# Router logits with the weights stationary and a folding product, and the shared expert's products in finer pieces between the routing's steps

## The diff under test

The logits are now made with the router's 64 columns of a block stationary and all 256 tokens moving; even blocks are summed in partitions 0 to 63 of a bank and odd blocks in 64 to 127. VectorE copies this to the new tile logT, and a product with a constant matrix (fold, two identities above each other) adds the halves and turns them, so that tokens are on partitions as before, now in bank 6. One group of turned rows lies between the two. The shared expert's eight blocks are issued in pieces of 3, 1, 1 and 3 between the routing's small products, where it was 4, 2 and 2. The first gather goes ahead of the turn of the shared hidden on TensorE; on VectorE the rests of the turned rows and the first picks, and on ScalarE the first copy of gathered tokens, change places accordingly.

```diff
--- before.py
+++ after.py
@@ -227,12 +227,13 @@
         ada_mix = sb("ada_mix", [2, 512])
         identr = sb("identr", [P], fp32r)
         negr = sb("negr", [P], fp32r)
-        consts = sb("consts", [4 * P + 64 + EXTRA + 6 + 2 * E + 2])
+        consts = sb("consts", [4 * P + 64 + EXTRA + 6 + 2 * E + 2 + E])
         ident, tri, neg, ones = (consts[:, P * i:P * i + P] for i in range(4))
-        lt8, iota, sel4, sel2, tie_row, cap_row, tie_col, number = (
+        lt8, iota, sel4, sel2, tie_row, cap_row, tie_col, number, fold = (
             consts[:, 4 * P + at:4 * P + at + n] for at, n in (
                 (0, 64), (64, EXTRA), (64 + EXTRA, 4), (68 + EXTRA, 2), (70 + EXTRA, E), (70 + EXTRA + E, E),
-                (70 + EXTRA + 2 * E, 1), (71 + EXTRA + 2 * E, 1)))
+                (70 + EXTRA + 2 * E, 1), (71 + EXTRA + 2 * E, 1),
+                (72 + EXTRA + 2 * E, E)))
         gates = sb("gates", [D])
         modc = sb("modc", [2, 2, KD])
         lbs = sb("lbs", [L, HG_H])
@@ -299,6 +300,7 @@
         cmp_ = sb("cmp", [2, TT * 64], stack=route)
         gm = sb("gm", [2, TT, 8], stack=route)
         t8 = sb("t8", [TT, 8], stack=route)
+        logT = sb("logT", [T], stack=route)
         route.close()
         yhi = sb("yhi", [D], fp32r, moe)
         ylo = sb("ylo", [D], fp32r, moe)
@@ -795,8 +797,8 @@
                 for i in range(2):
                     A(gates[:, 512 * i:512 * i + 512], pb[6 + i][:, :], ACT.Copy).then_inc(S["gates_f"], 1)
                 modulated(1, h2T, pb[0:4], S["h2_chunks"], S["h2_ready"])
-                act.wait_ge(S["logits"], 1)
-                A(sc[:, :, :], pb[7][:, 0:TT * E], ACT.Sigmoid).then_inc(S["scores"], 1)
+                act.wait_ge(S["logits"], 3)
+                A(sc[:, :, :], pb[6][:, 0:TT * E], ACT.Sigmoid).then_inc(S["scores"], 1)
 
                 for j in range(4):
                     act.wait_ge(S["rows_turned"], j + 1)
@@ -806,9 +808,9 @@
                 wait_pe_unit(act, l, U_MOE + 1)
                 silu_gate(0)
                 silu_gate(1)
+                tokens(0, 0, 0)
                 act.wait_ge(S["h_turned"], 1)
                 A(hidT[:, :, :], pb[4][:, :].rearrange("p (t c) -> p t c", t=TT), ACT.Copy).then_inc(S["hid_ready"], 1)
-                tokens(0, 0, 0)
                 tokens(1, 0, 1)
 
                 def pair_step(j, q, first=False):
@@ -1341,6 +1343,8 @@
                 for t in range(TT):
                     normed(t, xn2, S["ss_ffn"], S["xn2_ready"])
                 modulated(1, h2T, pb[0:4], S["h2_chunks"], S["h2_ready"])
+                dve.wait_ge(S["logits"], 1)
+                V.tensor_copy(logT[:, :], pb[7][:, 0:T]).then_inc(S["logits"], 1)
                 dve.wait_ge(S["gates_f"], 2)
                 dve.wait_ge(S["scores"], 1)
                 link(V.tensor_tensor(sel[:, :, :], sc[:, :, :], bcast(rbias[:, :], 1, TT), ALU.add))
@@ -1371,11 +1375,14 @@
                 own(V.tensor_tensor(scored, chosen, sc[:, :, :], ALU.mult), S["chosen"], 2)
                 link(V.tensor_reduce(wsum[:, 0, :], scored, AXL.X, ALU.add))
                 link(V.reciprocal(wsum[:, 1, :], wsum[:, 0, :]))
-                for j in range(4):
-                    cols = slice(512 * (j % 2), 512 * (j % 2) + 512)
-                    dve.wait_ge(S["xt_ready"], j + 1)
-                    V.tensor_tensor(xtlo[:, j // 2, cols], pb[j][:, :], xthi[:, j // 2, cols].bitcast(fp32),
-                                    ALU.subtract).then_inc(S["xt_rest"], 1)
+
+                def rows_rest(js):
+                    for j in js:
+                        cols = slice(512 * (j % 2), 512 * (j % 2) + 512)
+                        dve.wait_ge(S["xt_ready"], j + 1)
+                        V.tensor_tensor(xtlo[:, j // 2, cols], pb[j][:, :], xthi[:, j // 2, cols].bitcast(fp32),
+                                        ALU.subtract).then_inc(S["xt_rest"], 1)
+
                 dve.wait_ge(S["placed"], 1)
                 link(V.tensor_copy(key_col[:, 0:1], pb[7][:, E:E + 1]))
                 link(V.scalar_tensor_tensor(key[:, 0, :], pb[7][:, 0:E], float(E), tie_row, ALU.mult, ALU.add))
@@ -1383,6 +1390,7 @@
                 link(V.tensor_scalar(key[:, 1, :], key[:, 0, :], key_col[:, 1:2], None, ALU.is_gt))
                 link(V.tensor_reduce(key_col[:, 2:3], key[:, 1, :], AXL.X, ALU.add))
                 own(V.tensor_scalar(perm[:, :], iota[:, 0:E], key_col[:, 2:3], None, ALU.is_equal), S["chosen"], 3)
+                rows_rest((0, 1))
                 dve.wait_ge(S["placed"], 2)
                 own(V.tensor_copy(chosen_s[:, :, :], pb[6][:, 0:TT * E].rearrange("p (t e) -> p t e", t=TT)), S["chosen"], 4)
                 own(V.tensor_copy(order_ids[0:1, :], pb[6][0:1, 4 * E:5 * E]), S["chosen"], 5)
@@ -1390,17 +1398,18 @@
                 for t in range(TT):
                     V.tensor_scalar(wts[:, t, 0:E], pb[7][:, E * (TT + t):E * (TT + t) + E], wsum[:, 1, t:t + 1], SCALE, ALU.mult,
                                     ALU.mult).then_inc(S["wts"], 1)
+                rows_rest((2, 3))
 
                 dve.wait_ge(S["placed"], 3)
                 link(V.tensor_tensor(place[:, :, 0:E], pb[7][:, 0:TT * E].rearrange("p (t e) -> p t e", t=TT),
                                      chosen_s[:, :, :], ALU.mult))
                 link(V.tensor_scalar(place[:, :, 0:E], place[:, :, 0:E], -1.0, None, ALU.add))
+                make_pick(0, 0)
+                dve.wait_ge(S["wts"], TT)
+                weigh_pick(0, 0, 0)
                 dve.wait_ge(S["silu_g"], TT)
                 for t in range(TT):
                     V.tensor_tensor(h[:, t, :], sg[:, t, :], pb[4 + t][:, DE:2 * DE], ALU.mult).then_inc(S["h_ready"], 1)
-                make_pick(0, 0)
-                dve.wait_ge(S["wts"], TT)
-                weigh_pick(0, 0, 0)
                 tokens(0, 0, 0)
                 tokens(1, 0, 1)
 
@@ -1909,18 +1918,27 @@
                 pe.wait_ge(S["gates_f"], 2)
                 pe.wait_ge(S["h2_ready"], KD)
                 pe.wait_ge(S["x_mid"], 4)
+                for k in range(KD):
+                    side = slice(E * (k % 2), E * (k % 2) + E)
+                    ins = M(pb[7][side, 0:T], rw[:, k, :], h2T[:, k, :], start=k < 2, stop=k >= KD - 2)
+                ins.then_inc(S["logits"], 1)
+
+                def rows_turn(i):
+                    t, half = divmod(i, 2)
+                    for k in range(4):
+                        ins = TR(pb[2 * t + half][:, P * k:P * k + P], h2T[:, 4 * half + k, chunk(t)], ident[:, :])
+                    ins.then_inc(S["rows_turned"], 1)
+
+                rows_turn(0)
+                pe.wait_ge(S["logits"], 2)
                 for t in range(TT):
-                    for k in range(KD):
-                        ins = M(pb[7][:, E * t:E * t + E], h2T[:, k, chunk(t)], rw[:, k, :], start=k == 0, stop=k == KD - 1)
+                    ins = M(pb[6][:, E * t:E * t + E], logT[:, chunk(t)], fold[:, :], start=True, stop=True)
                 ins.then_inc(S["logits"], 1)
-
-                for t in range(TT):
-                    for half in range(2):
-                        for k in range(4):
-                            ins = TR(pb[2 * t + half][:, P * k:P * k + P], h2T[:, 4 * half + k, chunk(t)], ident[:, :])
-                        ins.then_inc(S["rows_turned"], 1)
-                shared_gate_up(l, 0)
+                for i in range(1, 4):
+                    rows_turn(i)
+                shared_gate_up(l, 0, range(0, 3))
                 pe.wait_ge(S["scores"], 1)
+                pe.wait_ge(S["chosen"], 2)
                 pe.wait_ge(S["chosen"], 2)
                 for t in range(TT):
                     M(pb[7][:, 0:E], ones[:, :], chosen[:, t, :], start=t == 0, stop=t == TT - 1)
@@ -1930,7 +1948,7 @@
                 for t in range(TT):
                     ins = TR(pb[6][:, P * t:P * t + P], both[:, t, :, :].rearrange("p i e -> p (i e)"), ident[:, :])
                 ins.then_inc(S["placed"], 1)
-                shared_gate_up(l, 1, range(0, 2))
+                shared_gate_up(l, 0, range(3, 4))
                 pe.wait_ge(S["chosen"], 3)
                 pe.wait_ge(S["xt_ready"], 5)
                 for part in range(2):
@@ -1941,19 +1959,20 @@
                 M(pb[6][0:1, 4 * E:5 * E], number[0:E, :], perm[0:E, :], start=True, stop=True)
                 M(pb[6][:, 5 * E:6 * E], key_col[0:E, 0:1].broadcast_to([E, P]), perm[0:E, :], start=True,
                   stop=True).then_inc(S["placed"], 1)
-                shared_gate_up(l, 1, range(2, 4))
+                shared_gate_up(l, 1, range(0, 1))
                 pe.wait_ge(S["chosen"], 4)
                 pe.wait_ge(S["wts"], TT)
                 M(pb[7][:, 0:E], tri[:, :], chosen_s[:, 0, :], start=True, stop=True)
                 M(pb[7][:, E:2 * E], tri[:, :], chosen_s[:, 1, :], start=True, stop=False)
                 M(pb[7][:, E:2 * E], ones[:, :], chosen_s[:, 0, :], start=False, stop=True).then_inc(S["placed"], 1)
```

(6 more changed lines are left out.)

## The program it belongs to

```python
def moe_ffn(h, router_w, router_bias, exp_gate, exp_up, exp_down, sh_gate, sh_up, sh_down):
    scores = sigmoid(tokens @ router_w)                  # 256 x 64
    sel = scores + router_bias
    grp_score = top_k(sel.reshape(n_tok, 8, 8), 2)[0].sum(-1)
    _, top_g = top_k(grp_score, 4)                       # 4 of 8 groups
    _, idx = top_k(where(expert_mask, sel, MASK_SCORE), 8)
    w = take_along_axis(scores, idx, axis=1)
    w = w / sum(w) * 2.5
    routed = sum over the chosen experts of w * swiglu(token, exp_gate[e], exp_up[e], exp_down[e])
    shared = swiglu(tokens, sh_gate, sh_up, sh_down)     # 1024 -> 256 -> 1024
    return routed + shared
```

## Baseline

| what | value |
|---|---|
| median of 3 runs | 1763.2 us (1755.47 to 1766.01) |
| profiled execution: its time, its span | 1763.34 us, 1761.5 us |
| TensorE matmul busy | 1601.3 us (91%) |
| VectorE busy | 529.2 us (30%) |
| ScalarE busy | 368.3 us (21%) |
| DMA, mean over the span | 300 GB/s |
| chain that ended last | PE 73%, DMA 14%, DVE 7%, ACT 3%, issue 2% |

### Its profile

The page is one execution under the profiler, slowest core; times in us unless marked ns, Lnnn a source line. Parts: engine busy times, 40 slices in busy tenths (PEclk is TensorE's granted clock), DMA queues, the critical chain, the costliest instruction groups (busy, mean ns, idle before and its releaser), DMA issues.

```text
span 1761.5 us, 22315 instructions
## 1 busy us (share of the span) xinstructions
PE 1601.3 (91%) x8046; PEld 933.8 (53%) x8047; DVE 529.2 (30%) x1096; ACT 368.3 (21%) x706; POOL 71.3 (4%) x245
## 2 busy tenths in 40 slices
PE   4999998989989999888979999898998999888984
PEld 2767785454434444443457788655444444344442
DVE  1412167343322222212234213763322222211213
ACT  1124235121111111111121233512111111111111
POOL 0111100000021000000000000000002100000000
PEclk8999999989999999999979999997999999999998
DMA  9876741187999999999967643206699999999994
GB/s 366 290 281 243 261 143 54 38 303 247 400 408 410 391 410 409 409 409 409 405 186 267 200 159 120 82 29 224 233 400 409 409 396 402 409 405 409 409 407 171
DMA packets 177474, 528.87 MB, mean 300 GB/s; under 512 B 18768, under 2 KB 64056, under 8 KB 173264
## 3 DMA queue, kind: packets, MB, share of 16 engines
q1 hardware_dynamic: 163856, 481.47, 72.0%
q0 software_dynamic: 8064, 42.00, 6.1%
q10 hardware_dynamic: 5440, 3.90, 0.7%
HBM read 526.27 MB, written 1.05 MB: 299 GB/s over the span
## 4 chain that ended last, share of the span: by engine, by line
PE 73%; DMA 14%; DVE 7%; ACT 3%; issue 2%; ACTq 0%; SPq 0%; DVEq 0%
PE pb L1611 18%; PE pb L1664 13%; PE pb L1580 10%; PE pb L1675 5%; PE pb L1622 5%; PE pb L1574 5%; PE pb L1823 4%; DMA ring_rest<-in_exp_down 4%; DMA ring_first<-in_exp_down 4%; DMA ring<-in_exp_down 4%; PE pb L1512 2%; PE pb L1596 2%; DMA ada_w<-in_ada_w 1%; PE pb L1834 1%; PE pb L1641 1%
## 5 line engine op out<-in xcount | busy, mean ns | idle before, releaser
L1611 PE MATMUL pb<-ring,xe 128*32 128x512 f32 (+2 forms) x1056 | 251.6, 613 | 13.1 <-DMA ring<-in_exp_up 6.8
L1580 PE MATMUL pb<-hT,ring 128*128 128x256 f32 x1024 | 235.8, 391 | 5.8 <-DVE pcol L1097 5.8
L1580 PEld LDWEIGHTS pb<-hT,ring 128*128 128x128 f32 x1024 | 198.7, 196 | 48.9 <-issue 18.0
L1021 DVE SCALAR_TENSOR_TENSOR h<-sg,wslot,pb 128x256 f32<-128x256 f32 x56 | 26.9, 480 | 439.9 <-ACT sg L609 399.8
L1664 PE MATMUL pb<-ring,hidT 128*64 128x512 f32 (+2 forms) x480 | 134.7, 693 | 25.0 <-DMA ring_first<-in_exp_down 13.4
L1070 DVE TENSOR_TENSOR ylo<-pb,yhi 128x512 fp32r<-128x512 f32 x112 | 77.4, 691 | 244.2 <-ACT yhi L632 244.2
L1611 PEld LDWEIGHTS pb<-ring,xe 128*32 128x32 f32 (+2 forms) x1056 | 76.8, 131 | 120.6 <-issue 120.0
L1611 PE MATMUL pb<-ada_w,xe 128*32 128x512 f32 (+2 forms) x432 | 139.3, 604 | 1.3 <-DMA ring_rest<-in_exp_up 1.3
L1622 PE MATMUL pb<-pick,xthi 128*128 128x256 f32 x480 | 134.2, 314 | 1.9 <-issue 1.7
L1611 PE MATMUL pb<-ring_rest,xe 128*64 128x512 f32 (+2 forms) x448 | 130.9, 596 | 2.2 <-DMA ring<-in_exp_up 2.2
L609 ACT ACTIVATE sg<-pb 128x256 f32<-128x256 f32 x60 | 22.9, 385 | 503.5 <-PE pb L1611 490.4
(11 more groups left out here) (343 smaller groups left out, 1776.6 us busy)
## 6 DMA issues: line engine op xcount, KB each, us to landing
ring<-in_exp_gate SPq DMA_DIRECT2D x132, 512.0 KB, 13.4
ring<-in_exp_up SPq DMA_DIRECT2D x132, 512.0 KB, 15.4
ring<-in_exp_down SPq DMA_DIRECT2D x60, 1024.0 KB, 16.3
ring<-in_w_in SPq DMA_DIRECT2D x44, 1024.0 KB, 6.0
ada_w<-in_ada_w POOLq DMA_DIRECT2D x40, 1024.0 KB, 7.4
ring_rest<-in_exp_down SPq DMA_DIRECT2D x40, 1024.0 KB, 16.7
ring_rest<-in_exp_gate SPq DMA_DIRECT2D x56, 512.0 KB, 13.8
ring_rest<-in_exp_up SPq DMA_DIRECT2D x56, 512.0 KB, 15.6
```

The costliest lines, as they stand in the source:

```text
L1021: V.scalar_tensor_tensor(h[:, 0, :], sg[:, 0, :], wslot[:, :], pb[4][:, DE:2 * DE], ALU.mult, ALU.mult).then_inc(S["h_ready"], 1)
L1580: ins = M(bank[:, T * c:T * c + T], w, hT[:, k, :], start=k == 0, stop=k == KD - 1)
L1611: ins = M(pb[4][room * side:room * side + room, :], xe[:, q // 2, kk, at:at + room], w[:, :, k, :], start=kk == 0, stop=kk == KD - 1)
```

## Forecast, written ahead of the run

TensorE was taken to bound the kernel where the change acts. Logits 2.3 us plus filled gaps 2.0 gave 4.3 us a layer, 8.6 in two, from 1763.2 to 1754.6 us; predicted 1754.5, range 1748 to 1761.

## Timing with the edit

New time over old: 0.9939, so faster.

| | before | after |
|---|---|---|
| median, runs of the comparison | 1758.02 us (9 runs, 1753.98 to 1766.01) | 1747.21 us (9 runs, 1743.56 to 1753.20) |
| profiled execution: span | 1761.5 us | 1750.5 us |

The ratio is 0.9939, with a 95% interval of 0.9922 to 0.9956: the kernel is 0.6% faster, 10.8 us. The median of before was 1763.2 us when only three of its runs were known, and 1758.0 with nine.

What follows compares the result with a forecast made beforehand.

Steps and rivals of the forecast that it cites:

- Logits bound by weight loads, halves that overlap: Logits: 16 products taking 7.06 us become 8 in two overlapping array halves, costing 3.5 us at half clock.
- The clock: From logits into shared product: rise still at 379.2 us keeps about 1.5 us; a sooner rise, up to 3.5.
- the logits' part: Logits to shared product, each layer: 2.3 us kept, taken between about 1.5 and up to 3.5.
- the earlier start of the shared product: After logits and turned rows: the shared product starts 2.7 us earlier, running at half speed until the clock rises.
- The gaps ahead of the turned hidden and the second gather: TensorE's idle 1.43 and 0.83 us there are mostly filled by the new order, saving 2.0 us a layer.
- The finer pieces just cover VectorE's steps: Shared product among the routing's small products: finer pieces, 1.7 us each, just cover VectorE's steps between.
- Gains are kept: After the first expert product: weight transfers run without pause but restart only after it, so time won should be kept.
- Faster by less than 1%: Whole kernel: a time within 1% of before was given chance 0.86; the predicted gain was 0.5%.
- The rival that a new wait and a later clock make the kernel slower: Later clock, plus VectorE or ScalarE wait gaps at each piece: costs 3 us a layer net, 1769 us; no separate chance.

## Looking back

### Why the prediction was right in direction and short in size

**The main cause of the 10.8 us is the new form of the logits, above all because TensorE's clock rises some 7 us earlier with it; about a third is the first gather's new place together with the finer pieces of the shared product.** With the new logits alone in the kernel before, TensorE's time from the first record of the logits to the end of the second gather fell by 4.4 us a layer (34.2 to 29.8 in layer one), and the whole kernel by 8.3 us (ratio 0.9953, 0.9934 to 0.9973). With everything but the logits it fell by 2.3 to 2.4 us a layer; the whole kernel's ratio was then 0.9982 (0.9962 to 1.0003), which can't be told from no change. Together they give 6.3 us a layer.

**Logits bound by weight loads, halves that overlap: right.** The forecast was that 16 products at 0.44 us would become 8 that cost 3.5 us at half clock, as two halves of the array overlap. In the old logits the weight loads were busy for 5.00 of 5 us. The new products took 3.3 us in layer one and 3.5 in layer two, with the last part at full clock, and 3.68 us in the one passage where all of them ran at half clock. With all eight in one half they took 5.2 us, and the time to the end of the second gather grew by 2.0. The Trainium skill, "TensorE: Matmul & The Clock Gate", section "Part 3: Packing small matmuls — row/col tiling", says that matmuls placed on different tiles of the array run concurrently; these runs agree for two halves of 64 columns.

**The clock: this is the step that failed.** The forecast took 2.3 us for the logits' part, between 1.5 us (the clock still rises at 379.2, 9.7 us in) and 3.5 us (it rises sooner), a bound for which it gave no terms. It measured 4.4, above the bound. The rise came 2.7 us after the logits began in layer one and 3.1 in layer two, inside the logits. So the products of the fold, the turned rows and the whole shared product ran at 2.4 GHz: the twelve later transposes took 1.3 us, and 2.4 at the old 0.2 us each, the fold 0.6 where I had 0.9, and no part of the shared product ran at half speed. I had reckoned the earlier start of the shared product at 2.7 us; it was 4.4 with the new logits alone (5.8 us after the logits began, 10.2 before). The larger part of the 4.4 us is the clock. Some 1 to 1.5 us are less work: the forecast had 1.5 for a rise at the old place, since a shared product that starts 2.7 us earlier but at half speed keeps about half of that. Some 3 to 3.5 us are the rise: it moved from 9.8 to 2.8 us after the start, and each microsecond less at half speed gives back up to a half. Both are estimates from these durations. A later rise shows the same price: with these logits and the old pieces the shared product started 6.0 us after the logits in layer two, where the rise came 3.2 us in, and 7.1 us in layer one, where it came 6.0 us in.

That it is what TensorE does, and not the time since it began, was shown twice. With the old logits kept and everything else changed, the clock rose 10.0 and 10.1 us in, as in the kernel before. With two blocks of the shared product (512 columns moving) put ahead of the old logits, it rose 3.2 and 3.1 us in, and the same 16 old products took 3.53 us instead of 7.06. Over all traces, two layers each, the rise came 9.8 to 10.2 us in wherever the old logits came first (four of four), and 2.7 to 4.2 us in with the new logits or the shared product first (eleven of twelve; the twelfth took 6.0). The Trainium skill says on the page "TensorE: Matmul & The Clock Gate", section "What's actually happening", that the default state is the throttled one and that activity releases it. The traces agree, and show besides that the old logits ran for their whole 7.06 us, busy without a gap, and were not followed by the rise until 2.7 to 3.1 us after their end.

**The gaps ahead of the turned hidden and the second gather: right in size, though the new order does not do it alone.** The forecast was 2.0 us a layer from filling 1.43 and 0.83 us of idle time, because the first gather runs while the hidden is made. The first gap went, the second shrank to 0.39, and the change without its new logits saved 2.3 to 2.4 us. With the turn of the hidden put back ahead of the first gather, idle times of 1.60 and 0.83 us came back and the time to the end of the second gather was 2.9 us longer. With the old, coarser pieces TensorE idled 1.53 us ahead of the first gather instead. Beside the new logits, in layer two, the new order alone saved 0.7 us and the finer pieces alone lost 1.1; both together saved 1.8.

**The finer pieces just cover VectorE's steps: right but for one.** TensorE waits 0.34 us for the chosen experts ahead of the first small product. The scores came 2.6 us earlier after the start of the logits than before (1.9 were forecast), and the routing ends 11.1 us after the logits begin, but three blocks of the shared product end at 10.9: it is now VectorE's routing, not TensorE, that ends last there. This wait is the known part of why the parts' 6.6 us in layer one became 6.3; in layer two 6.8 became 6.3, and 0.24 us of that stay open.

**Gains are kept: right.** The argument was that the transfers of weights restart only after the first expert product, so that they move with it. In layer one the first of them was issued 3.85 us after that product's start in both kernels, at 407.76 us before and 401.98 after. The spans from there on differed by less than 2 us between the two kernels (815.1 and 814.5 us in the first layer, 507.9 and 509.5 in the second).

**The range.** The sum was 8.6 us, 4.3 a layer. The traces show 6.3 a layer, 12.5 in all, and the medians 10.8 (7.7 to 13.7 by the interval of the ratio, so that the medians alone do not tell 8.6 from 12.5). The predicted time, 1754.5 us, was counted from a median of three runs, 1763.2 us, in a kernel whose runs spread over 12 us; nine runs gave 1758.0. The 5 us of that level, which is the spread of runs and not the mechanism, and the 2 us by which the medians' gain passed the sum together put the measured 1747.2 us just under the range's lower end of 1748. Faster by less than 1% was the likeliest case forecast, and it is what happened. The rival that a new wait and a later clock make the kernel slower did not come true here; the run with two blocks of the shared product ahead of the old logits, where TensorE waited 1.62 us and the clock fell, shows that it is a real one.

### What to carry to other kernels

Look at the granted clock of a stretch that follows idle time on TensorE, and at which products run first in it: here 16 products that mostly load weights cost 7.06 us for 3.53 us of work at full clock, and kept what followed at half clock. A product of a narrow matrix is cheaper with the narrow side stationary, alternating between two halves of the array and folded afterwards (3.3 us, a copy of 0.42 us hidden behind other work, and 0.6 us for the fold, against 7.06 at half clock). At full clock the old products took 3.53 us, so there the gain would be smaller; no run here has the new ones at full clock throughout. A new order and new pieces can be worth nothing or less alone and pay together, so measure the combinations. After a saving on the critical path, look again at which engine's result the next product waits for.

### What the runs showed of the hardware that was not expected

- The clock can rise within 2.7 to 4.2 us of TensorE's start or only after 9.8 to 10.2 us, with TensorE shown as busy in both cases; which products came first told the two apart, but one passage with the new logits took 6.0 us.
- A wait of 1.6 us and small products behind it were followed by 3.4 us at half clock in both layers of the run with the shared product first, and cost 1.7 us in the piece behind it. Waits of 1.53 us (old pieces) and 1.60 us (old place of the turn) ahead of the gathers were followed by half clock over the gathers in one layer of the run with the old pieces, and by gathers at full clock in the other three passages. Waits of 1.43 us ahead of the turned hidden were followed by half clock over the gathers in both layers of the run with the shared product first, and by full clock in the four passages of the kernel before and of the one with the new logits alone. What tells these cases apart was not tried.
- Runs of one kernel spread over 10 to 15 us (the kernel before 1749.4 to 1764.1 in 19 runs), while its time from the logits to the end of the second gather repeats within 0.2 us from layer to layer (34.21 and 34.39 us). A part worth 2.3 us a layer was plain in the traces and not in the medians.
